# Where the causal mask of the attention scores is applied

## The diff under test

The multiplication by the 0/1 mask, which read the scores from PSUM and wrote bf16 to SBUF, is replaced by a plain copy that the scheduler may give to ScalarE or VectorE, followed by a select in place on GpSimd that writes 0 where the key comes after the query.

```diff
                         sc = scb[g % 2]
-                        Vtt(sc.t[:, :].rearrange("p (h c) -> p h c", h=4), p_[:, :].rearrange("p (h c) -> p h c", h=4),
-                            cmask[:, :].unsqueeze(1).to_broadcast([128, 4, 128]), ALU.mult, pk + ["cmask"], sc.k())
+                        AV(sc.t[:, :], p_[:, :], pk, sc.k())
+                        v3 = sc.t[:, :].rearrange("p (h c) -> p h c", h=4)
+                        P.op("pool", lambda e: e.affine_select(out=v3, in_=v3, pattern=[[0, 4], [1, 128]], compare_op=ALU.is_ge,
+                                                               fill=0.0, base=0, channel_multiplier=-1), sc.k(), sc.k(), cost=0.9)
```

## What the kernel has to compute

```python
def gla_chunked(q, k, v, log_a):        # per head, chunks along the sequence
    b = jnp.cumsum(la, axis=3)
    q_dec = q * jnp.exp(b);  k_dec = k * jnp.exp(-b);  k_end = k * jnp.exp(b_last - b)
    scores = jnp.where(causal, jnp.einsum('bhncd,bhnsd->bhncs', q_dec, k_dec), 0.0)
    o_intra = jnp.einsum('bhncs,bhnsv->bhncv', scores, v)
    upd = jnp.einsum('bhncd,bhncv->bhndv', k_end, v)
    # state: S <- decay * S + upd, chunk after chunk
    return o_intra + jnp.einsum('bhncd,bhndv->bhncv', q_dec, s_prev)
```

## Baseline

| what | value |
|---|---|
| median of 3 runs | 1267.93 us (1267.23 to 1269.18) |
| the profiled execution | 1267.33 us, span of its slowest core 1265.7 us |
| spans, even cores / odd cores | 1264.5 to 1265.7 us / 1243.5 to 1244.9 us |
| TensorE (PE) busy | 1226.6 us, 97% |
| VectorE (DVE) busy | 721.4 us, 57% |
| ScalarE (ACT) busy | 432.0 us, 34% |
| GpSimd (POOL) busy | 96.3 us, 8% |
| masking of the scores on VectorE | 17 instructions, first at 96.3 us, last at 234.4 us |

### One profiled run, no edit

The page is one execution under the profiler, slowest core; times in us unless marked ns, Lnnn a source line. Parts: engine busy times, 40 slices in busy tenths (PEclk is TensorE's granted clock), DMA queues, the critical chain, the costliest instruction groups (busy, mean ns, idle before and its releaser), DMA issues.

```text
span 1265.7 us, 20253 instructions; the slowest of 8 cores (1243.5 to 1265.7 us)
## 1 busy us (share of the span) xinstructions
PE 1226.6 (97%) x7149; PEld 659.6 (52%) x7149; DVE 721.4 (57%) x1207; ACT 432.0 (34%) x981; POOL 96.3 (8%) x150
## 2 busy tenths in 40 slices
PE   3899999999999999999999999999999999999996
PEld 2665665555555555555555545555445545544553
DVE  3467876666666543333233476766656656654766
ACT  3487876431111332111111255421111121123553
POOL 3004343200000000000000000000000000000000
PEclk9899999999999999999999999999999999999998
DMA  8930100535346312112222900032120430033222
GB/s 224 242 107 2 51 2 34 117 64 108 63 76 101 74 34 34 34 34 37 44 38 58 308 2 1 11 74 47 31 57 1 67 67 2 1 67 68 84 104 98
DMA packets 16170, 84.42 MB, mean 67 GB/s; under 512 B 2128, under 2 KB 2224, under 8 KB 10432
## 3 DMA queue, kind: packets, MB, share of 16 engines
q0 software_dynamic: 8784, 58.76, 23.7%
q1 hardware_dynamic: 7136, 24.03, 5.1%
q10 hardware_dynamic: 144, 0.26, 0.1%
HBM read 124.40 MB, written 8.91 MB: 105 GB/s over the span
## 4 chain that ended last, share of the span: by engine, by line
PE 91%; DMA 4%; issue 1%; ACT 1%; DVE 1%; POOL 1%; POOLq 0%; DVEq 0%; ACTq 0%
PE psf L489 89%; DMA wsl_a<-w_ada 3%; PE psf L499 2%; DMA wsl_a<-w_conv 1%; ACT Bt_a L434 0%; ACT hT_a L475 0%; DVE Bt_a L482 0%; DVE x_a L456 0%; POOL xb_a L572 0%; DVE tmp_a L441 0%; POOL wsl_a L535 0%; POOL S_bf_a L450 0%; DVE scb_a L441 0%; DVE x_a L441 0%; POOLq L1561 0%
## 5 line engine op out<-in xcount | busy, mean ns | idle before, releaser
L489 PE MATMUL psf<-hT_a,wsl_a 128*128 128x384 bf16 (+1 forms) x3488 | 662.3, 346 | 2.1 <-DMA wsl_a<-w_conv 1.0
L489 PEld LDWEIGHTS psf<-hT_a,wsl_a 128*128 128x128 bf16 x3488 | 339.8, 98 | 296.4 <-issue 3.0
L434 ACT ACTIVATE tmp_a<-psf 128x512 f32<-128x512 f32 (+1 forms) x280 | 149.1, 533 | 530.5 <-PE psf L489 518.1
L489 PE MATMUL psf<-wsl_a,aT_a 128*128 128x512 bf16 (+1 forms) x1096 | 238.1, 377 | 0.0
L489 PEld LDWEIGHTS psf<-wsl_a,aT_a 128*128 128x128 bf16 x1096 | 107.2, 98 | 126.2 <-issue 0.2
L441 DVE TENSOR_TENSOR tmp_a<-tmp_a,psf 128x384 f32<-128x384 f32 (+1 forms) x80 | 48.6, 607 | 158.7 <-ACT tmp_a L434 158.7
L441 DVE TENSOR_TENSOR aT_a<-tmp_a 128x384 bf16<-128x384 f32 (+1 forms) x128 | 78.5, 616 | 96.2 <-ACT tmp_a L434 94.7
L441 DVE TENSOR_TENSOR x_a<-x_a,tmp_a 128x512 f32<-128x512 f32 x171 | 117.6, 689 | 18.4 <-DVE tmp_a L441 3.5
L441 DVE TENSOR_TENSOR tmp_a<-psf,g2b_a 128x512 f32<-128x512 f32 (+1 forms) x137 | 94.0, 686 | 59.7 <-PE psf L489 58.8
L450 POOL TENSOR_SCALAR S_bf_a<-S_a,dec 128x256 bf16<-128x256 f32 x64 | 58.5, 933 | 125.8 <-DVE S_a L456 125.7
L489 PE MATMUL psf<-ogT_a,wsl_a 128*128 128x384 bf16 (+1 forms) x320 | 65.4, 347 | 0.0
(11 more groups left out here) (157 smaller groups left out, 901.3 us busy)
## 6 DMA issues: line engine op xcount, KB each, us to landing
wsl_a<-w POOLq DMA_DIRECT2D x16, 1024.0 KB, 9.6
wsl_a<-w_ada POOLq DMA_DIRECT2D x12, 1024.0 KB, 13.1
x_a<-x_cur SPq DMA_DIRECT2D x17, 512.0 KB, 6.7
wsl_a<-w_merge POOLq DMA_DIRECT2D x8, 1024.0 KB, 8.8
out<-x_a SPq DMA_DIRECT2D x15, 512.0 KB, 2.6
wsl_a<-w_conv POOLq DMA_DIRECT2D x8, 768.0 KB, 8.2
xb_a<-x_cur SPq DMA_DIRECT2D x9, 512.0 KB, 4.5
xb_a<-x_cur POOLq DMA_DIRECT2D x8, 512.0 KB, 19.9
```

The lines of the kernel that those rows point to most:

```text
L434: P.op("act", lambda e: e.activation(out=out, in_=in_, func=func, **kw), r, w, cost=0.19 + 0.00083 * size(in_) + (0.2 if "accum_out" in kw ...
L489: ins = e.matmul(out=o, lhsT=l, rhs=rh, start=st, stop=sp_)
```

## Forecast, written ahead of the run

The prediction took TensorE to bound the kernel. About 1 us of load delay against about 1 us fewer VectorE waits, with order shifts of 1 or 2 us, summed to 0 to +1 us: 1268.5 us, range 1264.5 to 1273.0.

## Measured

Change in run time: +0.17%.

| | kernel before | kernel after |
|---|---|---|
| median of 20 runs, same chip | 1268.12 us | 1270.33 us |
| ratio, 95% interval | | 1.0017 [1.0011, 1.0024] |
| spans of the even cores, profiled execution | 1264.5 to 1265.7 us | 1266.8 to 1268.9 us |
| TensorE / VectorE / ScalarE / GpSimd busy, slowest core | 1226.6 / 721.4 / 432.0 / 96.3 us | 1224.5 / 717.3 / 436.4 / 107.1 us |

The change costs about 2.2 us. The stretches of the stage that answer to the earlier trace rows, kernel after, core 0: length, busy time of TensorE, its weight loads, VectorE, ScalarE and GpSimd with the number of instructions, then TensorE's granted clock, the DMA share and GB/s.

The account below looks back on a forecast made before the run.

Parts of the forecast that it names:

- a change within 0.2%: Whole kernel: the time stays within 0.2% of the kernel before, chance 0.48; faster by more 0.22, slower by more 0.30.
- The place: The sensitive place: the end of the scores' stage, where GpSimd issues a weight load that TensorE at 233.4 us follows.
- The sum of the terms: Whole kernel: about 1 us of load delay against about 1 us fewer VectorE waits, with order shifts; 0 to +1 us.
- Work is moved between engines that don't bound the stage: 150 to 240 us: VectorE loses 11.5 us of multiplications; ScalarE gains copies, GpSimd 10 to 20 us of selects.
- The select's estimate of 0.6 to 1.2 us: GpSimd: one select on a 128x512 tile, four times the elements of the existing 295 ns one, costs 0.6 to 1.2 us.
- Most of the select's delay is covered: Scores come later by about one select, 0.6 to 1.2 us; TensorE's dense work put between covers most of this.
- A select ahead of the load's issue delays it by its own length, about 1 us: End of the stage, GpSimd's queue: a select standing before the weight load's issue delays that load by about 1 us.
- Fewer waits for VectorE, about 1 us: In the scores' stage: fewer waits for VectorE, about 1 us, stand against the load's delay.
- The order can move the end by 1 or 2 us either way: All engines: the recorded order is made anew from changed costs, which can move the end 1 or 2 us either way.

## Review

### Why the prediction was right, and what it had not seen

The prediction was 1268.5 us, with a range of 1264.5 to 1273.0 us and a change within 0.2% as the likeliest case; measured were 1270.33 us, 0.17% above the kernel before. The place was right, and so was the range. The sum of the terms, 0 to +1 us, was too small: measured were +2.2 us. Of its terms one had the wrong mechanism, one did not come, and the clock was missing. That the time stayed within 0.2% is in part luck: the end of the kernel, which no term names, became 1.5 us shorter and hid about as much as one fall of the clock costs.

**Main cause.** The new order of the work, and not the select itself, leaves TensorE without work ahead of the first convolution matmul, which waits for its weights: 2.5 to 2.7 us on each even core, against 1.0 to 1.3 us of waiting ahead of that matmul before. Behind that hole TensorE runs at about half clock, and 16 matmuls that take 3.61 us at full clock take 5.30 us. Three runs show it. Without the selects but in the new order the kernel is as slow as with them (ratio to the kernel before 1.0017). With dummy matmuls in the hole the clock behind it stayed at 1.00 on all four even cores, and the ratio falls from 1.0017 [1.0011, 1.0024] to 1.0005 [0.9996, 1.0014]. With the needed weight load issued ahead of a larger one that stood before it, it falls to 0.9996 [0.9986, 1.0005], so the time is back where it was.

**How the loss divides.** The hole is not all of it. Counted from work at about 63 us that both kernels do alike, the last matmul of the run without the selects comes 2.0 us later than before on the two even cores whose clock did not fall, 3.5 us on the one where it fell behind the hole, and 5.1 us on the one where it had also fallen near 180 us, behind about 1.6 us of waiting for VectorE. So, by this one execution, the waits of the new order cost about 2.0 us and each fall of the clock about 1.6 us. In the changed kernel it is 3.7 and 3.8 us on two cores with one fall, and 5.5 and 5.3 us on two cores with both, the slowest among them. Behind the last matmul 1.5 us come back. With the two loads exchanged the last matmul comes 0.6 to 0.8 us later than before on the three cores whose clock did not fall: the exchange takes away the fall at the hole and about 1.2 us of waiting. The kernel before waits there too, about 1 us, and the same exchange in it was not run.

**"Work is moved between engines that don't bound the stage": right.** VectorE is busy for 717.3 us instead of 721.4 us, ScalarE for 436.4 instead of 432.0 us, GpSimd for 107.1 instead of 96.3 us. Leaving all selects out of the new order changed nothing. The select's estimate of 0.6 to 1.2 us was met at its lower end, 0.634 us.

**"Most of the select's delay is covered": right, but through the order.** In the old order, with the selects only put in behind copies on VectorE, TensorE waits for them four times, 2.6 us on the slowest core, and the kernel is at 1.0015 [1.0005, 1.0024]. Counted from 63 us, the last matmul comes 2.3 us later there on three even cores, without a lower clock in the stage, and 4.0 us on the fourth, whose clock fell: about what the waits and one fall cost in the new order. In the new order TensorE never waits for a select. The scheduler, told of a longer way for the scores, moved other work in between, and the other waits, the hole at the end of the stage first, are what that left behind.

**"A select ahead of the load's issue delays it by its own length, about 1 us": right place, wrong mechanism.** The issue did come later, 223.59 instead of 221.63 us on the slowest core. But the last select ahead of it had ended 0.7 us before the state scaling that came next, and GpSimd was waiting for VectorE in between. TensorE's own work was late by the same 1.97 us there (the transposes at 229.65 instead of 227.68 us), from waits and a lower clock near 172 to 180 us. The other even cores show the same: the load is issued 0.62, 2.37 and 2.83 us later, and TensorE's transposes come 0.62, 2.35 and 2.83 us later. TensorE then caught up on the load: it had four fewer matmuls to do ahead of the hole and no short waits, so it reached the hole only 0.8 us later than before while the load landed 2.2 us later. The wait grew by about the difference.

**"Fewer waits for VectorE, about 1 us": did not come.** On the slowest core, TensorE's waits for VectorE in the stage went from 2.2 us (1.6, 0.4 and 0.2 us) to 3.4 us (1.5, 1.1, 0.5 and 0.3 us). What VectorE gave away was not what TensorE was waiting for.

**"The order can move the end by 1 or 2 us either way": right, and the largest of the terms named.** The same instructions in three orders gave 1.0017, 1.0006 [0.9996, 1.0015] (the scheduler told 0.64 us for a select instead of 0.9 us) and 0.9996 (the two loads exchanged).

**Missing: the clock.** The sum priced a hole of TensorE at its length. On the slowest core the hole of 2.6 us was followed by slices of 3 us with a granted clock of 0.82 and 0.61, near 1.2 GHz instead of 2.4 GHz for part of them; 16 matmuls behind the hole take 1.7 us more (5.30 against 3.61 us). The same happened at 174 to 180 us, with slices of 0.58 and 0.85. Of the 80 spans of even cores in the 20 timed runs of the change, the 43 with a mean clock of 0.992 or 0.993 are 1268.3 us long on average, the 20 with 0.994 are 1266.4 us.
The Trainium skill describes the same course in "TensorE: Matmul & The Clock Gate", section "HAM oscillation — how this bites in real kernels": a wait for a DMA between two batches of matmuls lets the clock fall to half, and the next batch starts cold. By that rule the wait is paid a second time in the matmuls behind it, and the trace of the changed kernel agrees, with 5.30 against 3.61 us. The Trainium skill's example has it at each wait, and its waits are longer; here two of the four even cores of the run without the selects kept their clock behind a wait of 2.6 us.

**The end of the kernel, in part not explained.** On the slowest core the last matmul ended 4.7 us later than in the kernel before, but the span grew by 3.2 us only: the end behind the last matmul took 10.0 instead of 11.5 us. Of this 1.0 us goes with the order: from the last matmul to the issue of the last store it is 6.1 us in the kernel before and in the old order with the selects put in, and 5.1 us in the changed kernel and without the selects. From that issue to the end it is 5.5 us before, 4.9 us in the changed kernel and 4.4 us in the old order with the selects, on another chip; that part stays open. The differences of ratios above are between jobs, each with an interval of about 0.1% either way: that the loss goes with the load is clear from them, its division is not, and rests on the traces of single executions.

### What to carry to other kernels

Where one engine is full and a scheduler fixes the order, price a change by the waits of that engine in the new order, not by the work that moves; in the order made for it the select cost nothing, and that order cost 0.17%. A hole of TensorE costs more than its length when a lower clock follows it, so look at the granted clock behind each wait, and at which load ends it: issuing the needed load before a larger one that is needed later gave back 2.7 us. Make sure from the buffers' numbers which load that is.

### What the runs showed that I had not expected

- The same hole is not followed by half clock each time. In the profiled execution of the changed kernel all four even cores fell behind waits of 2.5 to 2.7 us. In the run without the selects two of four fell, behind waits of 2.3 us, while the two with waits of 2.6 us did not. In the order that the scheduler made when told 0.64 us for a select, none fell behind waits of 1.8 to 2.5 us. About 1.6 us of waiting between 171 and 177 us was followed by a lower clock on two of the four even cores of the changed kernel, and on 12 of the 24 even cores of the six profiled executions that have its order or nearly so. So in these runs the length of the wait alone does not tell whether the clock falls; what else decides it stays open. As the slowest core sets the time, a fall on one of the four is enough to be paid.
- Dummy matmuls made the kernel faster by about 1.5 us where TensorE was idle, and slower by 2.4 us (2.10 us of matmuls) where it was busy, both by ratios with intervals of about 0.1%.
- Issuing one weight load 1.58 us later, behind 768 KB more, let TensorE start 3.6 us later (239.43 instead of 235.83 us) while the transfers ran at about 210 GB/s in all.
